# Shared expert weights reloaded in halves in a streaming encoder layer

## The chip, the cores and the metric

The kernel runs on one core of a Trainium2 chip. The metric is the device time of one execution in microseconds (us). TensorE does the matrix products; VectorE (DVE), ScalarE (ACT) and GpSimd (POOL) do elementwise work; SyncE (SP) issues transfers. SP, ACT and POOL each have a DMA queue of their own; the profile calls them q1, q10 and q0. All three are served by the same 16 DMA engines.

## The reference, cut to what matters

The program is one layer of a hybrid encoder over 1152 tokens of width 1024: an attention and a recurrent branch, a merge, and a mixture of experts. Only the experts matter here. A router gives every token two of 32 experts; an expert is two products to 512 columns, a gate, and one product back:

```python
def run(args):
    xb, e = args
    return (jax.nn.silu(xb @ wg[e]) * (xb @ wu[e])) @ wd[e]
```

The result is scaled by the router's weight and added to the token's row. All weights are float32: 1024 x 512 for `wg` and `wu`, 512 x 1024 for `wd`, 2 MB each, 6 MB per expert, 192 MB in all.

## The kernel before, in words

The stages run one after another: projection, recurrence, attention, merge with router, experts. The function `experts` works in 24 units. A unit is 128 rows: 96 slots of one expert of its own and 32 slots of an expert that three units share. Three units are a group; the eight groups go through eight shared experts.

TensorE multiplies four strips of 32 rows at once (`strips`, line 2325): three against the unit's own weights, the fourth against the shared ones. So each product of a unit (gate, up, down) needs two weight tiles, an own one and a shared one. The own tiles `eg`, `eu`, `ed` have two buffers each; the shared gate `fg` has two; the shared up `fu` and the shared down `fd` have one each.

TensorE's order in iteration u is written out by hand: gate of unit u, transposes of the hidden values of unit u-1 (line 2353), up of unit u, transposes of the rows of unit u+1 (line 2333), down of unit u-1. Gate and up run over 8 blocks k of the 1024 rows. Down runs first over columns 0 to 511 (c = 0, four blocks k), then over columns 512 to 1023 (c = 1).

Three engines issue the loads, each in program order behind its semaphore waits:

- SP loads the own tiles: `eg` two units ahead after each gate product (line 2164), `eu` two units ahead after each up product (line 2167), `ed` after each down product (line 2170).
- ACT loads the shared tiles once a group: `fg` in the middle unit (line 2239), `fu` when the third up product of the group is done (line 2247), `fd` when the third down product of the group is done (line 2250). ACT also computes the gate's function, copies `hT` out of the accumulator and scales the results to `ys`.
- POOL gathers the rows of each unit and adds the results to the outputs.

The first `fu` and `fd` are loaded by SP during the merge stage (lines 1842 and 1845). In memory a row of `wg` or `wu` in the layout `(p k) f` gives each partition 8 blocks of 512 numbers in one run of 16 KB; a row of `wd` gives each partition four blocks of 1024 numbers, again one run of 16 KB.

Of the kernel before, what the change touches and what calls it, by code (L numbers as in the profile page):

```python
# [33 lines left out]
P = 128  # L34
D = 1024
KC = D // P
# [14 lines left out]
FF = 512  # L51
# [21 lines left out]
def unit_experts(u):  # L73

    g, half, j = u // 6, u // 3 % 2, u % 3
    return 8 * ((g + 1) % NG) + 3 * half + j, 8 * g + 6 + half


def host_constants():
# [1628 lines left out]
def merge(nc, A, T, ps):  # L1708
# [4 lines left out]
    with ExitStack() as ctx:  # L1713
        m = Memory(nc, ctx)
# [93 lines left out]
        @block.sync  # L1808
        def _(sp):
            def gates(t):  # L1810
                if t >= 2:
                    sp.wait_ge(s_mg, 2 * t - 2)
                sp.dma_start(gt[:, t % 2, :, :, :], T.g_dram[t].rearrange("p (c g n) -> p c g n", c=2, g=2)).then_inc(s_gt[t % 2], 16)

            def inputs(t):
                if t >= RING:
                    sp.wait_ge(s_oh[t % RING], 16 * (t // RING))
                    sp.wait_ge(s_xo, t - RING + 1)
                    sp.wait_ge(s_xp, t - RING + 1)
                src = A.x_sample.rearrange("b s d -> (b s) d") if t == ST else A.x_prompt[0, t * P:(t + 1) * P, :]  # L1820
                sp.dma_start(hr[:, t % RING, :], src).then_inc(s_hr[t % RING], 16)

            for s in range(STEPS):
                if here(s + 1):
                    gates(s + 1)
                if here(s - 2):
                    sp.wait_ge(s_h, s - 1)
                    dst = A.y_sample.rearrange("b s d -> (b s) d") if s - 2 == ST else A.y_prompt[0, (s - 2) * P:(s - 1) * P, :]
                    sp.dma_start(dst, hr[:, (s - 2) % RING, :]).then_inc(s_oh[(s - 2) % RING], 16)
                if here(s):  # L1830
                    inputs(s)
                if here(s - 2):
                    sp.wait_ge(s_xo, s - 1)
                    sp.dma_start(T.x_dram[(s - 2) * P:(s - 1) * P, :], xo[:, :]).then_inc(s_ox, 16)
                if s == NT - 1:
                    sp.wait_ge(s_mg, 2 * NT)
                    e = unit_experts(1)[0]
                    sp.dma_start(T.eg[1][:, :, :], A.w_expert_gate[0, e].rearrange("(p k) f -> p k f", k=KC)).then_inc(T.s_eg[1], 16)
                    sp.dma_start(T.eu[1][:, :, :], A.w_expert_up[0, e].rearrange("(p k) f -> p k f", k=KC)).then_inc(T.s_eu[1], 16)
                    sp.dma_start(T.ed[1][:, :, :], A.w_expert_down[0, e].rearrange("(p k) f -> p k f", k=FF // P)).then_inc(T.s_ed[1], 16)  # L1840
                    sp.dma_start(T.fg[0][:, :, :], A.w_expert_gate[0, unit_experts(0)[1]].rearrange("(p k) f -> p k f", k=KC)).then_inc(T.s_fg[0], 16)
                    sp.dma_start(T.fu[:, :, :], A.w_expert_up[0, unit_experts(0)[1]].rearrange("(p k) f -> p k f", k=KC)).then_inc(T.s_fu, 16)
                if s == NT:
                    sp.wait_ge(s_po, NT)
                    sp.dma_start(T.fd[:, :, :], A.w_expert_down[0, unit_experts(0)[1]].rearrange("(p k) f -> p k f", k=FF // P)).then_inc(T.s_fd, 16)
            for n in range(RING):
                sp.wait_ge(s_oh[n], 16 * ((NT + RING - 1 - n) // RING))
            sp.wait_ge(s_ox, 16 * NT)
            sp.wait_ge(s_sc, 32 * NT)
            with nc.allow_non_contiguous_dma(reason="slot tables"):  # L1850
                own_slots(sp, 0, NG - 1)
                shared_slots(sp, 0)
# [264 lines left out]
def experts(nc, A, T, ps):  # L2117
# [3 lines left out]
    with ExitStack() as ctx:  # L2121
        m = Memory(nc, ctx)
# [22 lines left out]
        s_xc = m.sem("e_xc")  # L2145
        s_g = m.sem("e_g")
        s_u = m.sem("e_u")
        s_sg = m.sem("e_sg")
        s_h = m.sem("e_h")
        s_hp = m.sem("e_hp")  # L2150
# [8 lines left out]
        shared = lambda g: unit_experts(3 * g)[1]  # L2159
# [54 lines left out]
        @block.scalar  # L2214
        def _(act):
            act.preload_act_table_set("natural_log_exp_and_others")

            def product(u):
                act.wait_ge(s_d, u + 1)
                if u >= 2:  # L2220
                    act.wait_ge(s_add, 32 * (u - 1))
                for c in range(2):
                    act.activation(ys[:, u % 2, c * 512:c * 512 + 512], ps[2 + c][:, :], ACT.Copy, scale=T.slots[:, u, 1:2])  # L2223
                act.drain().then_inc(s_y, 1)

            for u in range(UNITS + 1):
                if here(u):
                    act.wait_ge(s_g, u + 1)
                    if u >= 1:
                        act.wait_ge(s_h, u)  # L2230
                    act.activation(act_[:, :], ps[0][:, :], ACT.Exp, scale=-1.0)
                    act.drain()
                    act.activation(act_[:, :], act_[:, :], ACT.Ln, bias=1.0)
                    act.drain()
                    act.activation(act_[:, :], act_[:, :], ACT.Exp, scale=-1.0).then_inc(s_sg, 1)
                g, j = u // 3, u % 3
                if j == 1 and 3 * g + 3 < UNITS:
                    e = shared(g + 1)
                    act.dma_start(T.fg[(g + 1) % 2][:, :, :], A.w_expert_gate[0, e].rearrange("(p k) f -> p k f", k=KC)).then_inc(T.s_fg[(g + 1) % 2], 16)
                if here(u - 1):  # L2240
                    act.wait_ge(s_hp, u)
                    if u >= 2:
                        act.wait_ge(s_d, u - 1)
                    act.copy(hT[:, :], ps[6][:, :]).then_inc(s_hc, 1)
                    if j == 2 and u + 1 < UNITS:
                        act.wait_ge(s_u, u + 1)
                        act.dma_start(T.fu[:, :, :], A.w_expert_up[0, shared(g + 1)].rearrange("(p k) f -> p k f", k=KC)).then_inc(T.s_fu, 16)
                    if j == 0 and u < UNITS:
                        act.wait_ge(s_d, u)
                        act.dma_start(T.fd[:, :, :], A.w_expert_down[0, shared(g)].rearrange("(p k) f -> p k f", k=FF // P)).then_inc(T.s_fd, 16)  # L2250
                    product(u - 1)

        @block.vector
# [67 lines left out]
        def _(pe):  # L2321
            def strips(bank, rows, mine, other, start, stop):
                for q in range(4):
                    c = slice(STRIP * q, STRIP * q + STRIP)
                    last = pe.matmul(bank[c, :], rows[:, c], mine if q < 3 else other, start=start, stop=stop)  # L2325
                return last
# [10 lines left out]
            for u in range(UNITS + 1):  # L2337
                g, n = u // 3, u % 2
                if here(u):
# [5 lines left out]
                    for k in range(KC):  # L2345
                        last = strips(ps[0], xsT[:, n, k * P:(k + 1) * P], T.eg[n][:, k, :], T.fg[g % 2][:, k, :], k == 0, k == KC - 1)
                    last.then_inc(s_g, 1)
                if here(u - 1):
# [3 lines left out]
                    for k in range(FF // P):  # L2352
                        last = pe.transpose(ps[6][:, k * P:(k + 1) * P], hid[:, k * P:(k + 1) * P], T.eye[:, :])  # L2353
                    last.then_inc(s_hp, 1)
                if here(u):
                    pe.wait_ge(T.s_eu[n], 16 * (u // 2 + 1))
                    pe.wait_ge(T.s_fu, 16 * (g + 1))
                    for k in range(KC):
                        last = strips(ps[1], xsT[:, n, k * P:(k + 1) * P], T.eu[n][:, k, :], T.fu[:, k, :], k == 0, k == KC - 1)
                    last.then_inc(s_u, 1)  # L2360
                if u == 0:
                    pe.matmul(ps[7][:, 0:NE], T.ones[:, :], T.cum[:, :], start=True, stop=True).then_inc(s_cnt, 1)
# [2 lines left out]
                if here(u - 1):  # L2365
                    g1, n1 = (u - 1) // 3, (u - 1) % 2
                    pe.wait_ge(s_hc, u)
                    pe.wait_ge(T.s_ed[n1], 16 * ((u - 1) // 2 + 1))
                    pe.wait_ge(T.s_fd, 16 * (g1 + 1))
                    if u >= 2:  # L2370
                        pe.wait_ge(s_y, u - 1)
                    for c in range(2):
                        cols = slice(c * 512, c * 512 + 512)
                        for k in range(FF // P):
                            last = strips(ps[2 + c], hT[:, k * P:(k + 1) * P], T.ed[n1][:, k, cols], T.fd[:, k, cols],
                                          k == 0, k == FF // P - 1)
                    last.then_inc(s_d, 1)


# [174 lines left out]
def program(nc, A):  # L2554
    with ExitStack() as ctx:
        T = Names()
        ps = [ctx.enter_context(nc.psum_tensor(f"ps{i}", [P, 512], F32)) for i in range(8)]
        m = Memory(nc, ctx)
# [24 lines left out]
        T.fu, T.fd = at("fu", w_shape, 100832), at("fd", d_shape, 117216)  # L2583
        T.s_eg, T.s_eu, T.s_ed = ([m.sem(f"e_{w}{n}") for n in range(2)] for w in ("wg", "wu", "wd"))
        T.s_fg = [m.sem(f"e_fg{n}") for n in range(2)]
        T.s_fu, T.s_fd = m.sem("e_fu"), m.sem("e_fd")
        T.s_slots = m.sem("e_slots")
        T.s_xs = [m.sem(f"e_xs{n}") for n in range(2)]
        T.s_add = m.sem("e_add")
# [18 lines left out]
        with ExitStack() as mix:  # L2608
            m = Memory(nc, mix)
# [3 lines left out]
            with ExitStack() as rec:  # L2613
                m = Memory(nc, rec)
# [84 lines left out]
```

## Time and profile before

| what | value |
|---|---|
| median of 3 runs | 1735.56 us (1735.11 to 1736.09) |
| the profiled execution | 1736.96 us, span 1735.1 us |
| TensorE (PE) busy | 1643.8 us, 95% of the span |
| expert stage | from about 1158 us to the end |
| 24 units: own `eg`, `eu`, `ed` loads by SP | 2048 KB each, median 20.2, 20.2, 20.9 us to landing |
| shared `fg`, `fd` loads by ACT, 7 each | 2048 KB each, median 18.3, 15.1 us to landing |

Busy time is an average over all stages; what the change touches lies in the last third. There TensorE and the DMA engines are both close to fully busy. A row of a wait names the engine and line that waited, what it waited for, the total, the count and the longest.

### The profile page before, as it was taken

The page shows a single profiled execution, that of the slowest core. Times are in us where ns is not written, and L with a number is a line of the kernel's source. Part 1 is how long each engine was busy: PE and PEld are TensorE (multiplying, and loading weights), DVE is VectorE, ACT ScalarE, POOL GpSimd, SP SyncE. Part 2 cuts the span into 40 slices and gives each one's busy share as a digit, 9 for nine tenths or more (in the row PEclk, how much of TensorE's full clock was granted, in tenths as well). Part 3 has the DMA queues.
Part 4 walks back from the last instruction along what each step waited for, and adds up shares of the span by engine and source line. Part 5 has one row for each costly group of instructions (what it writes and reads, how often), then busy time and mean ns, then how long its engine had stood idle before and what let it go on. Part 6 is the DMA issues. An engine that isn't in the chain of part 4 may idle for free. (4 is left out here: it accounts for less than half of the span.)

```text
span 1735.1 us, 26481 instructions
## 1 busy us (share of the span) xinstructions
PE 1643.8 (95%) x10427; PEld 774.6 (45%) x10427; DVE 502.4 (29%) x1163; ACT 485.9 (28%) x1146; POOL 206.2 (12%) x195
## 2 busy tenths in 40 slices
PE   7999999999998999999989999959999999999996
PEld 3545575555564455555444554523333333333332
DVE  2111145565635332332323333322111110111110
ACT  2255225545533444554101001101111111111111
POOL 0000002222231000000100000021111111111112
PEclk9999999999998999999999999969999999999999
DMA  4342121101158200102353321637999999999983
GB/s 147 110 123 94 64 85 30 38 36 36 37 179 279 73 31 32 58 30 88 126 199 128 123 97 61 267 114 307 371 398 397 402 397 399 406 394 364 407 313 76
DMA packets 84515, 317.42 MB, mean 183 GB/s; under 512 B 18040, under 2 KB 41552, under 8 KB 70816
## 3 DMA queue, kind: packets, MB, share of 16 engines
q1 hardware_dynamic: 65392, 235.67, 35.7%
q10 hardware_dynamic: 6192, 54.54, 7.7%
q0 software_dynamic: 12832, 25.84, 5.7%
q8 instruction: 70, 1.15, 0.3%
q14 instruction: 29, 0.24, 0.0%
HBM read 280.92 MB, written 56.56 MB: 194 GB/s over the span
## 5 line engine op out<-in xcount | busy, mean ns | idle before, releaser
L2325 PE MATMUL ps<-eu,xsT 128*32 128x512 f32 x1152 | 171.3, 599 | 7.0 <-DMA fu<-w_expert_up 6.9
L2325 PE MATMUL ps<-eg,xsT 128*32 128x512 f32 x1152 | 173.4, 604 | 4.6 <-DVE hid L2272 3.2
L2325 PE MATMUL ps<-ed,hT 128*32 128x512 f32 x1152 | 169.6, 594 | 4.3 <-DMA fd<-w_expert_down 2.6
L1578 PE MATMUL ps<-wg,xt 128*128 128x512 f32 x384 | 173.3, 599 | 0.0
L2325 PE MATMUL ps<-fg,xsT 128*32 128x512 f32 x384 | 173.0, 605 | 0.0
L2325 PE MATMUL ps<-fu,xsT 128*32 128x512 f32 x384 | 171.0, 599 | 0.0
L2325 PE MATMUL ps<-fd,hT 128*32 128x512 f32 x384 | 169.3, 594 | 0.0
L2260 DVE TENSOR_TENSOR xsT<-ps,wnT 128x512 f32<-128x512 f32 x48 | 30.9, 686 | 454.1 <-PE ps L2333 454.1
L2067 PE MATMUL ps<-wo,mgT 128*128 128x512 f32 x288 | 127.6, 596 | 8.1 <-DMA wo<-w_out 5.3
L2223 ACT ACTIVATE ys<-ps,slots 128x512 f32<-128x512 f32 x48 | 30.4, 684 | 323.9 <-PE ps L2325 276.8
L2051 PE MATMUL ps<-wb,wide 128*128 128x512 f32 x256 | 112.6, 593 | 1.9 <-PEq L1090 1.9
L1578 PEld LDWEIGHTS ps<-wg,xt 128*128 128x128 f32 x384 | 69.9, 190 | 83.1 <-issue 83.1
L2325 PEld LDWEIGHTS ps<-eg,xsT 128*32 128x32 f32 x1152 | 50.1, 112 | 120.1 <-issue 118.3
L2325 PEld LDWEIGHTS ps<-eu,xsT 128*32 128x32 f32 x1152 | 47.6, 111 | 111.5 <-issue 111.5
L276 PE MATMUL ps<-wide,wbuf 128*128 128x512 f32 (+1 forms) x288 | 96.5, 491 | 0.0
L2325 PEld LDWEIGHTS ps<-ed,hT 128*32 128x32 f32 x1152 | 46.9, 110 | 107.9 <-issue 106.1
L288 PE MATMUL ps<-wbuf,wide 128*128 128x512 f32 (+1 forms) x216 | 82.8, 534 | 3.5 <-DMA wbuf<-w_in 3.0
L2067 PEld LDWEIGHTS ps<-wo,mgT 128*128 128x128 f32 x288 | 53.4, 190 | 70.9 <-issue 64.9
L2198 POOL DMA_INDIRECT y_prompt<-ys,idx x24 | 38.1, 1586 | 334.9 <-DMA y_sample<-ys,l_idx 282.8
L2051 PEld LDWEIGHTS ps<-wb,wide 128*128 128x128 f32 x256 | 48.0, 190 | 58.9 <-issue 58.9
L968 PE MATMUL ps<-wgt,wide 128*128 128x512 f32 x144 | 70.0, 610 | 0.0
L958 PE MATMUL ps<-whg,wide 128*128 128x512 f32 x144 | 69.8, 617 | 0.0
(353 smaller groups left out, 2271.5 us busy)
## 6 DMA issues: line engine op xcount, KB each, us to landing
eg<-w_expert_gate SPq DMA_DIRECT2D x23, 2048.0 KB, 20.2
eu<-w_expert_up SPq DMA_DIRECT2D x23, 2048.0 KB, 20.2
ed<-w_expert_down SPq DMA_DIRECT2D x23, 2048.0 KB, 20.9
fg<-w_expert_gate ACTq DMA_DIRECT2D x7, 2048.0 KB, 18.3
fu<-w_expert_up ACTq DMA_DIRECT2D x7, 2048.0 KB
fd<-w_expert_down ACTq DMA_DIRECT2D x7, 2048.0 KB, 15.1
gt<-g_dram SPq DMA_DIRECT2D x9, 1024.0 KB, 6.0
g_dram<-gb SPq DMA_DIRECT2D x9, 768.0 KB, 3.3
```

The source lines that it names most:

```text
L276: last = pe.matmul(bank[:, 0:tn], w(k)[:, a * P:(a + 1) * P], T.xnT[:, k, t0:t0 + tn], start=(k == 0), stop=(k == KC - 1))
L288: last = pe.matmul(bank[0:rows(a), 0:n], T.xnT[:, k, c0:c1], w(k)[:, 0:n], start=(k == 0), stop=(k == KC - 1))
L958: mm = pe.matmul(psh[:, :], XK(b, k), whg[:, k, :], start=(k == 0), stop=(k == KC - 1))
L968: mm = pe.matmul(bank[:, :], XK(b, k), wgt[:, k, :], start=(k == 0), stop=(k == KC - 1))
L1578: mm = pe.matmul(ps[2 + (n + j) % 2][:, :], x, wg[j][:, k, :], start=(k == 0), stop=(k == KC - 1))
L2051: last = pe.matmul(ps[2 * c + g][:, :], T.mixT[:, t, kk * P:(kk + 1) * P], wb[c][:, kk, :], start=(k == 0), stop=(k == H - 1))
L2067: last = pe.matmul(ps[6 + c][:, :], mgT[:, k * P:(k + 1) * P], wo[:, k, c * 512:c * 512 + 512], start=(k == 0), stop=(k == KC - 1))
L2198: pool.indirect_dma_start(out=A.y_prompt[0], out_offset=bass.IndirectOffsetOnAxis(ap=T.idx[:, u:u + 1].bitcast(U32), axis=0), in_=ys[:, u ...
L2223: act.activation(ys[:, u % 2, c * 512:c * 512 + 512], ps[2 + c][:, :], ACT.Copy, scale=T.slots[:, u, 1:2])
L2260: last = dve.tensor_tensor(xsT[:, u % 2, c * 512:c * 512 + 512].rearrange("p (k n) -> p k n", n=P), ps[4 + c][:, :].rearrange("p (k n) -> ...
L2325: last = pe.matmul(bank[c, :], rows[:, c], mine if q < 3 else other, start=start, stop=stop)
```

## The change

`fu` and `fd` are loaded in halves, each with its own semaphore. For `fu` a half is four of the eight blocks k; for `fd` a half is one half of the columns. TensorE signals after the fourth block of up (`s_u0`) and after c = 0 of down (`s_d0`). ACT issues the first half of the next load behind that signal and the second half behind the signal that it waited for before. TensorE waits for the first half before block 0 (or c = 0) and for the second before block 4 (or c = 1). The sizes, the order of the products and the number of bytes stay.

```diff
+def shared_up(A, T, g, b):
+    k = slice(KC // 2 * b, KC // 2 * (b + 1))
+    return T.fu[:, k, :], A.w_expert_up[0, unit_experts(3 * g)[1]].rearrange("(p k) f -> p k f", k=KC)[:, k, :]
+def shared_down(A, T, g, b):
+    c = slice(512 * b, 512 * (b + 1))
+    return T.fd[:, :, c], A.w_expert_down[0, unit_experts(3 * g)[1]].rearrange("(p k) f -> p k f", k=FF // P)[:, :, c]
...
                     if j == 2 and u + 1 < UNITS:
+                        act.wait_ge(s_u0, u + 1)
+                        act.dma_start(*shared_up(A, T, g + 1, 0)).then_inc(T.s_fu[0], 16)
                         act.wait_ge(s_u, u + 1)
-                        act.dma_start(T.fu[:, :, :], A.w_expert_up[0, shared(g + 1)].rearrange("(p k) f -> p k f", k=KC)).then_inc(T.s_fu, 16)
+                        act.dma_start(*shared_up(A, T, g + 1, 1)).then_inc(T.s_fu[1], 16)
                     if j == 0 and u < UNITS:
+                        act.wait_ge(s_d0, u)
+                        act.dma_start(*shared_down(A, T, g, 0)).then_inc(T.s_fd[0], 16)
                         act.wait_ge(s_d, u)
-                        act.dma_start(T.fd[:, :, :], A.w_expert_down[0, shared(g)].rearrange("(p k) f -> p k f", k=FF // P)).then_inc(T.s_fd, 16)
+                        act.dma_start(*shared_down(A, T, g, 1)).then_inc(T.s_fd[1], 16)
...
-                    pe.wait_ge(T.s_fu, 16 * (g + 1))
                     for k in range(KC):
+                        if k % (KC // 2) == 0:
+                            pe.wait_ge(T.s_fu[k // (KC // 2)], 16 * (g + 1))
                         last = strips(ps[1], xsT[:, n, k * P:(k + 1) * P], T.eu[n][:, k, :], T.fu[:, k, :], k == 0, k == KC - 1)
+                        if k == KC // 2 - 1:
+                            last.then_inc(s_u0, 1)
...
-                    pe.wait_ge(T.s_fd, 16 * (g1 + 1))
                     for c in range(2):
+                        pe.wait_ge(T.s_fd[c], 16 * (g1 + 1))
                         cols = slice(c * 512, c * 512 + 512)
                         for k in range(FF // P):
                             last = strips(ps[2 + c], hT[:, k * P:(k + 1) * P], T.ed[n1][:, k, cols], T.fd[:, k, cols],
                                           k == 0, k == FF // P - 1)
+                        if c == 0:
+                            last.then_inc(s_d0, 1)
```

SP's first loads of `fu` and `fd` are split in the same way.

Where the order moves, first on ACT, before, in the first unit of a group, around the load of `fd`. A name behind "waits" is that of a semaphore's number, which an earlier stage may have named: `w_in0` is `s_d`, `w_in2` is `s_hp`, `w_in3` is `s_h`, `s_xt` is `s_g`, and `e_add` counts POOL's additions.

```order
L2231 ACTIVATE act__7016<-ps 128x512 [waits w_in3,s_xt]
L2233 ACTIVATE act__7016<-act__7016 128x512
L2235 ACTIVATE act__7016<-act__7016 128x512
L2244 COPY hT<-ps 128x512 [waits w_in0,w_in2]
L2250 DMA fd<-w_expert_down 128x4096 [waits w_in0]
L2223 ACTIVATE ys<-ps,slots 128x512 [waits e_add,w_in0]
L2223 ACTIVATE ys<-ps,slots 128x512
```

The same place on ACT after the change, with 16 lines more in the file; here `s_keep` is `s_d` and `w_in1` is the new `s_d0`.

```order
L2247 ACTIVATE act__7018<-ps 128x512 [waits x_in1,s_rstd]
L2249 ACTIVATE act__7018<-act__7018 128x512
L2251 ACTIVATE act__7018<-act__7018 128x512
L2260 COPY hT<-ps 128x512 [waits s_keep,x_in0]
L2268 DMA fd<-w_expert_down 128x4x512 [waits w_in1]
L2270 DMA fd<-w_expert_down 128x4x512 [waits s_keep]
L2239 ACTIVATE ys<-ps,slots 128x512 [waits e_add,s_keep]
L2239 ACTIVATE ys<-ps,slots 128x512
```

One load in one run of 4096 numbers per partition has become two, each of four runs of 512 numbers per partition. The place between the copy of `hT` and the scaling to `ys` is the same.

On TensorE before, from the transposes of a unit's rows into the down product; `e_fd` is the semaphore of `fd`, `e_wd0` that of `ed`, `w_in1` is `s_hc`.

```order
L2333 MATMUL ps<-eye,xs 128x128 x7
L2325 MATMUL ps<-ed_53,hT 32x512 [waits e_fd,e_wd0,w_in1]
L2325 MATMUL ps<-ed_53,hT 32x512 x2
L2325 MATMUL ps<-fd,hT 32x512
L2325 MATMUL ps<-ed_53,hT 32x512 x3
L2325 MATMUL ps<-fd,hT 32x512
```

The same place after; `e_fd0` and `e_fd1` are the semaphores of the halves.

```order
L2353 MATMUL ps<-eye,xs 128x128 x7
L2345 MATMUL ps<-ed_53,hT 32x512 [waits e_fd0,e_wd0,s_vec]
L2345 MATMUL ps<-ed_53,hT 32x512 x2
L2345 MATMUL ps<-fd,hT 32x512
L2345 MATMUL ps<-ed_53,hT 32x512 x3
L2345 MATMUL ps<-fd,hT 32x512
L2345 MATMUL ps<-ed_53,hT 32x512 x3
L2345 MATMUL ps<-fd,hT 32x512
L2345 MATMUL ps<-ed_53,hT 32x512 x3
L2345 MATMUL ps<-fd,hT 32x512
L2345 MATMUL ps<-ed_53,hT 32x512 [waits e_fd1]
L2345 MATMUL ps<-ed_53,hT 32x512 x2
```

The wait for the whole tile at the start of the product is now a wait for the first half, and a second wait stands in the middle. The order of the matmuls is the same.

## Rows read from the trace of the kernel before

**Rows 1.** Stretches: window, length, busy time (instructions) per engine, clock, DMA share, GB/s

```profile
1260.00:1327.00 67.00, 65.42 (x600) 22.51 (x596) 8.93 (x12) 9.68 (x17) 11.96 (x9) 1.00 1.00 395
...
1532.00:1604.00 72.00, 69.28 (x616) 22.84 (x612) 8.98 (x12) 10.78 (x18) 12.63 (x9) 0.98 0.98 386
```

**Rows 2.** Waits, 1100 us to the end: total us, times, longest us

```profile
PE ps L2325 <- DMA fu<-w_expert_up: 6.9, 4, 2.7
...
PE ps L2325 <- DMA fd<-w_expert_down: 2.6, 2, 1.6
```

**Rows 3.** Chain of work that ended last: start us, us, what

```profile
1313.04 1.02 PE ps L2333 x8
1314.06 13.87 PE ps L2325 x128
1327.93 0.59 PE ps L2353 x4
1328.52 7.00 PE ps L2325 x64
...
1388.62 16.26 DMA fd<-w_expert_down
...
1426.73 16.49 DMA fu<-w_expert_up
...
1520.56 13.87 PE ps L2325 x128
```

**Rows 4.** Line L2250, the seven loads of `fd` by ACT

```profile
DMA to landing us min/median/max: 14.0/15.1/16.7
```

**Rows 5.** Tile `eg`, its loads

```profile
DMA to landing us min/median/max: 8.5/20.0/27.9
```

**Rows 6.** Timeline of TensorE: start us, us of one, operation, [idle before]

```profile
1582.71 0.66 PE L2325 MATMUL ps<-eu,xsT 128*32 128x512 f32 x3 [2.72 <-DMA fu<-w_expert_up]
...
1583.14 1.08 PE L2325 MATMUL ps<-eu,xsT 128*32 128x512 f32 x3
```

**Rows 7.** Stretches, columns as in rows 1: two up products

```profile
1582.71:1591.41 8.70, 8.70 (x64) 2.82 (x64) 0.00 (x0) 0.00 (x0) 1.58 (x1) 0.80 0.88 365
...
1653.58:1660.58 7.00, 7.00 (x64) 2.36 (x64) 0.00 (x0) 0.30 (x1) 0.00 (x0) 1.00 1.03 427
```

**Rows 8.** Timeline of TensorE before the second of these products

```profile
1653.58 0.63 PE L2325 MATMUL ps<-eu,xsT 128*32 128x512 f32 x3 [1.65 <-DMA fu<-w_expert_up]
```

**Rows 9.** DMA queues, 870 to 872 us: packets, MB, share of 16 engines

```profile
q10 hardware_dynamic: 389, 0.77, 104.5%
```

**Rows 10.** DMA queues, 1260 to 1680 us

```profile
q1 hardware_dynamic: 7768, 113.15, 64.6%
q10 hardware_dynamic: 2625, 38.29, 21.6%
q0 software_dynamic: 7597, 13.97, 13.2%
```

**Rows 11.** DMA queues, 862 to 868 us

```profile
q1 hardware_dynamic: 306, 1.65, 66.7%
q10 hardware_dynamic: 306, 0.63, 27.0%
```

**Rows 12.** Timeline of SP, 1515 to 1545 us

```profile
1519.59 0.33 SPq L2167 DMA_DIRECT2D eu<-w_expert_up  x1
1527.63 0.33 SPq L2170 DMA_DIRECT2D ed<-w_expert_down  x1
1534.49 0.33 SPq L2164 DMA_DIRECT2D eg<-w_expert_gate  x1
1542.09 0.33 SPq L2167 DMA_DIRECT2D eu<-w_expert_up  x1
```

**Rows 13.** Timeline of ACT, 1515 to 1545 us

```profile
1527.63 0.36 ACTq L2250 DMA_DIRECT2D fd<-w_expert_down  x1
...
1535.88 0.33 ACTq L2239 DMA_DIRECT2D fg<-w_expert_gate  x1
```

More of the change, by code:

```diff
@@ L1841, in _ @@
                     sp.dma_start(T.fg[0][:, :, :], A.w_expert_gate[0, unit_experts(0)[1]].rearrange("(p k) f -> p k f", k=KC)).then_inc(T.s_fg[0], 16)
-                    sp.dma_start(T.fu[:, :, :], A.w_expert_up[0, unit_experts(0)[1]].rearrange("(p k) f -> p k f", k=KC)).then_inc(T.s_fu, 16)
+                    for b in range(2):
+                        sp.dma_start(*shared_up(A, T, 0, b)).then_inc(T.s_fu[b], 16)
                 if s == NT:
                     sp.wait_ge(s_po, NT)
-                    sp.dma_start(T.fd[:, :, :], A.w_expert_down[0, unit_experts(0)[1]].rearrange("(p k) f -> p k f", k=FF // P)).then_inc(T.s_fd, 16)
+                    for b in range(2):
+                        sp.dma_start(*shared_down(A, T, 0, b)).then_inc(T.s_fd[b], 16)
             for n in range(RING):
@@ L2147, in experts @@
         s_u = m.sem("e_u")
+        s_u0 = m.sem("e_u0")
+        s_d0 = m.sem("e_d0")
         s_sg = m.sem("e_sg")
@@ L2585, in program @@
         T.s_fg = [m.sem(f"e_fg{n}") for n in range(2)]
-        T.s_fu, T.s_fd = m.sem("e_fu"), m.sem("e_fd")
+        T.s_fu, T.s_fd = ([m.sem(f"e_{w}{n}") for n in range(2)] for w in ("fu", "fd"))
         T.s_slots = m.sem("e_slots")
```

## The prediction

> **What bounds the kernel now.** I read the expert stage alone, since nothing before it changes but three load instructions. First the table of stretches, one for each group of three units [rows 1]: TensorE is busy for 65 to 69 of every 67 to 72 us, and the sixteen DMA engines are busy for all of it (share 0.98 to 1.01 in six stretches, of which two stand there). So the stage has two limits almost level: TensorE sets the end, and the DMA engines have nothing to spare. Then the waits [rows 2]: in the expert stage TensorE waits 6.9 us for `fu` in four places and 2.6 us for `fd` in two. Waits for the own experts' weights do not occur. Third the chain of waits [rows 3]: a unit without a wait is 13.87 (down and gate) + 0.59 + 7.00 + 1.02 = 22.48 us, and a load of `fd` or `fu` stands on the chain for about 16.3 to 16.5 us where it is late.
>
> Why the shared loads are the late ones: a shared load is issued when the last product on the old weights ends, and the next product on that buffer starts 1.02 + 13.87 + 0.59 us = 15.5 us later for up (and, with one product of up in place of one of down, the same for down). `fd` lands 14.0 to 16.7 us after its issue [rows 4]. The own loads land up to 27.9 us after theirs [rows 5] and are never late, because they have two units.
>
> **The change part by part.**
>
> *What it removes.* The 9.5 us of waits [rows 2], if each half has 3.5 us more, half of a 7.0 us product. One wait, of 2.72 us [rows 6], was followed by matmuls of 1.08 us in place of 0.60: the granted clock of the next 8.70 us averages 0.80, part of it at 1.2 instead of 2.4 GHz, against 1.00 over a 7.00 us product elsewhere [rows 7], though that product too came after a wait, of 1.65 us [rows 8]. So the longest wait costs 1.7 us more. Removed at most: 9.5 + 1.7 = 11.2 us.
>
> *`fu` in halves.* A half is four of the eight blocks of a row, which lie together: 128 pieces of 8 KB. Both halves together are 16 pieces per DMA engine where there were 8 of 16 KB, and the first half starts 3.5 us earlier. I take these waits as gone; by the bounds below the second half has 3.5 us in hand even if it takes its 16 turns one by one.
>
> *`fd` in halves.* This is the part that decides. A half is 512 of 1024 columns of each of four rows, so its pieces are no longer 16 KB in one run but 512 runs of 2 KB: 32 per engine and half, 64 for both, where there were 8. The cost of moving them is small: 389 packets of 2 KB in a stretch of 2 us at 104.5% of 16 engines [rows 9] is 0.086 us each, 64 of them 5.5 us, against 8 packets of 16 KB. Those cost 0.62 us: 38.29 MB in 21.6% of 16 x 420 us is 2337 packets in 1452 us of engine time [rows 10]. So 5.5 against 5.0 us.
>
> The price is in the turns. In the merge stage the ACT queue (q10) loaded `wo` in 2 KB packets while the SP queue (q1) moved larger ones, 5.4 KB on average. Over 6 us, with the engines busy throughout, both moved exactly 306 packets, 0.63 MB against 1.65 MB [rows 11]. Each engine gives the queues one packet in turn, whatever its size. Today a shared load is 8 turns against 8 SP packets of the same size. After the change `fd` needs 64 turns, and every SP packet that stands there in the meantime goes first.
>
> The Trainium skill ("DMA: Bandwidth & Descriptors", section "Queues, rings and completion order") has it otherwise: an engine switches queues only after a whole packet of typically 9 to 17 descriptors. If the 2 KB pieces went 16 to a turn, a half would need two turns and be in time; that is the first rival. The equal counts speak against it.
>
> Now one reload of `fd`. Let t = 0 be the end of the first half of the last down product, when the first half of `fd` is issued. The second half is wanted one unit later, at t = 22.5 us. For the reload whose down product starts at 1520.56 [rows 3], t = 0 is 1524.1. The SP queue was given [rows 12] `eu` at t = -4.5, `ed` at +3.5, `eg` at +10.4 and `eu` at +18.0: four loads, 8 packets per engine each, 32 x 0.62 = 19.8 us. The 64 small packets take 5.5 us, and POOL's queue (q0) takes 13.2% of the time [rows 10], 3.0 us in 22.5. Sum 28.3 us. With 64 turns to take, none of the 32 SP packets can be passed. The 3.5 us that a load of 5.0 us takes beyond its packets (shortest 8.5 us [rows 5]) lies partly at the start, where SP's packets fill it, and partly at the end; I add 1.2 us, a third. The second half lands at t = 29.5: TensorE waits 7.0 us in the middle of the down product.
>
> Bounds: if `eu` at -4.5 is already through, 24 packets, the wait is 2.0 us. If the SP queue is a load behind, as landings of 20 us and more against 8.5 show [rows 5], it is 12.0 us. I stay in the middle, since a wait also stops SP's issues and lets its backlog shrink. The wait is longer than 2.72 us, so the clock should fall each time: 1.7 us, bounded by 0 and twice that. The reloads number seven; the last meets an SP queue that has only two loads left to give, so six count.
>
> Sum: 6 x (7.0 + 1.7) = 52.2 us added, 11.2 removed, net +41.0. The profiled execution took 1736.96 us; that gives 1778.0. It stands 1.4 us above the median of the runs, so against the median I say **1776.6, rounded to 1776**.
>
> *The rest.* 24 waits more on `fu[1]` and 24 on `fd[1]` stand inside products; where they are met they should cost nothing: a boundary between two products with four waits (down to gate) lies inside the 13.87 us for two products of about 6.9. Each at 0.1 us would be 4.8 us. On ACT the first wait stands behind the copy of `hT`, and `ys` follows the second DMA as it followed the only one, so nothing is held up that was not. The load of `fg`, 8.25 us behind `fd` in the same queue [rows 13], comes later, but is wanted only two units on. SP's first loads of both buffers are issued before the stage begins; I count nothing for them.
>
> **The rivals.**
>
> *The halves arrive in time.* An engine takes several 2 KB packets of one queue before it turns; from four a turn on, 16 turns x 0.62 + 5.5 + 3.0 + 1.2 = 19.6 us, under 22.5. Then all 11.2 us are gained: 1735.6 - 11.2 = 1724.4. For it: the skill's rule, and the DMA engines' total work hardly grows. Against it: 306 to 306. 9%.
>
> *The SP queue keeps its backlog.* The wait is the upper bound, 12.0 us, with the clock: 6 x 13.7 - 11.2 = +71, 1807. For it: DMA share 1.00 in every group. Against it: during a wait the engines work on and SP issues nothing. 12%.
>
> *The waits only move.* 24 packets, 2.0 us each, no loss of clock: 12 added, 11.2 removed, 1736. For it: 24 is what is issued within the unit. Against it: the fourth load is issued 4.5 us before, and needs 8.5 alone. 6%.
>
> **How the numbers follow.** My case has 73%, with waits of 4 to 9 us: 6 x (4.0 + 1.7) - 11.2 = +23 and 6 x (9.0 + 1.7) - 11.2 = +53, that is 1758 to 1789. The range of 1740 to 1800 leaves out the first rival, the third, and part of the second. A difference under 0.2% cannot be told from none here. Faster 0.09 is the first rival; within 0.2%, 0.06, the third; slower 0.85.
>
> **What would show it.** In the profile after: two DMA issues of 1024 KB each for `fu` and `fd`; TensorE waiting for `fd` some six times, 5 to 9 us each, between the eighth and ninth group of four matmuls of a down product, not at its start; no waits for `fu`; q10 with some 7 x 1024 packets of 2 KB; a granted clock under 1.00 after each wait; landings of own loads shorter than now, and a DMA share under 1.00 in the groups. The forecast is wrong if the second half lands under 19 us after its issue, or if SP's packets do not go first.

## The result, and the profile after

The changed kernel takes 1778.16 us (median of 4 runs, 1776.5 to 1784.56) against 1735.34 us; the ratio is 1.025 with a 95% interval of 1.0228 to 1.0272. 1776 was forecast. The profiled execution has a span of 1776.8 us against 1735.1, 41.7 us more.

First the table of stretches of the kernel after, columns as in [rows 1], one reload of `fd` in each:

```profile
1270.00:1341.00 71.00, 64.55 (x568) 20.43 (x569) 8.96 (x12) 10.79 (x18) 12.63 (x9) 0.95 0.94 361
...
1413.00:1491.00 78.00, 70.35 (x616) 22.13 (x612) 8.94 (x12) 10.79 (x18) 12.63 (x9) 0.93 0.93 355
```

A stretch of three units takes 71 to 78 us where it took 67 to 72, the granted clock is 0.93 to 0.98 in the six stretches (before 0.98 to 1.00), and the DMA engines, fully busy before, now have pauses: their share is 0.93 to 0.96 in five of the six. Then TensorE's waits in the expert stage (total, times, longest), which stand against [rows 2]:

```profile
PE ps L2345 <- DMA fd<-w_expert_down: 35.7, 6, 7.7
```

No wait for `fu` is left; six waits for `fd` have come. The timeline of TensorE shows where one stands, between the eighth and the ninth group of four matmuls of a down product:

```profile
1421.49 0.61 PE L2345 MATMUL ps<-ed,hT 128*32 128x512 f32 x3
1421.51 0.59 PE L2345 MATMUL ps<-fd,hT 128*32 128x512 f32 x1
1429.76 1.07 PE L2345 MATMUL ps<-ed,hT 128*32 128x512 f32 x3 [7.65 <-DMA fd<-w_expert_down]
1429.78 1.06 PE L2345 MATMUL ps<-fd,hT 128*32 128x512 f32 x1
```

The matmul before the wait takes 0.61 us, the one behind it 1.07. The row of the stretch behind the wait, columns as in [rows 1], has a granted clock of 0.55:

```profile
1429.76:1436.01 6.25, 6.25 (x34) 1.50 (x37) 0.00 (x0) 0.00 (x0) 0.00 (x0) 0.55 0.28 115
```

After 7.65 us of idling the clock has fallen to its lower level, 1.2 of 2.4 GHz. What that costs stands in the chain of waits, whose `x96` rows are the rest of a down product and the next gate product:

```profile
1255.36 25.39 DMA fd<-w_expert_down
1280.80 12.68 PE ps L2345 x96
...
1331.64 21.06 DMA fd<-w_expert_down
1352.74 12.20 PE ps L2345 x96
...
1403.12 26.60 DMA fd<-w_expert_down
1429.76 13.29 PE ps L2345 x96
...
1481.21 25.23 DMA fd<-w_expert_down
1506.48 12.48 PE ps L2345 x96
...
1557.13 26.08 DMA fd<-w_expert_down
1583.25 13.34 PE ps L2345 x96
...
1634.76 24.98 DMA fd<-w_expert_down
1659.78 12.63 PE ps L2345 x96
```

Without a fall of the clock 96 such matmuls take 10.51 us (a row of the third experiment below). The six rows add up to 76.62 us, so the clock costs 13.6 us, 2.3 on average and 1.7 to 2.8 each.

Who is late is told by the landings of `fd`'s first half, its second half, `fu`'s second half, and the own tile `eg`, in this order:

```profile
DMA to landing us min/median/max: 7.5/7.8/13.1
DMA to landing us min/median/max: 14.7/25.2/26.6
DMA to landing us min/median/max: 12.8/13.9/16.8
DMA to landing us min/median/max: 8.5/10.6/12.1
```

The first half of `fd` passes quickly, the second takes 25 us, and the own `eg` loads, which took 20.0 [rows 5], take 10.6: their queue is no longer behind. The DMA queues in two stretches of one reload show how this comes about, first 1403 to 1405 us, then 1407 to 1411 us (packets, MB, share of 16 engines):

```profile
q10 hardware_dynamic: 323, 0.66, 87.9%
q0 software_dynamic: 36, 0.09, 11.4%
q1 hardware_dynamic: 2, 0.00, 0.1%
...
q1 hardware_dynamic: 84, 1.38, 86.2%
q10 hardware_dynamic: 82, 0.17, 11.3%
```

While SP's queue is empty, the ACT queue moves 323 packets of 2 KB in 2 us. As soon as SP has packets of 16 KB, it moves 82 in 4 us, against 84 of SP's. One packet each, in turn, though SP's are eight times as large. The totals alone would also fit longer turns of equal length on both queues. But in each single microsecond from 1407 to 1411 SP's and ACT's counts are 22 and 17, 21 and 23, 20 and 22, 21 and 20. Until 1409.98 SP's queue held only `ed`, eight packets per engine, about 5 us of work that all engines got at about the same time; had an engine taken them in one turn, ACT's packets would have stopped meanwhile.

### The profile page after: what moved, and what is told of

It reads as the page before. It is cut to its first block, busy times and chain, and to the rows that moved or that the text cites. A ratio compares the mean times of both kernels' runs of the same rounds, so it can differ in the third digit from the quotient of the medians.

```text
span 1776.8 us, 26497 instructions
## 1 busy us (share of the span) xinstructions
PE 1660.9 (93%) x10427; PEld 771.9 (43%) x10427; DVE 502.4 (28%) x1163; ACT 486.0 (27%) x1146; POOL 206.2 (12%) x195
## 4 chain that ended last, share of the span: by engine, by line
PE 38%; DMA 10%; issue 2%; POOL 0%; DVE 0%; POOLq 0%; ACTq 0%; ACT 0%; DVEq 0%
PE ps L2345 23%; DMA fd<-w_expert_down 8%; PE ps L2081 6%; PE ps L2065 5%; DMA wo<-w_out 1%; PE ps L2353 1%; PE ps L2119 1%; PE ps L2373 1%; PE ps L2095 0%; PE ps L2104 0%; POOL tab L1886 0%; DMA xs<-x_dram,idx 0%; POOLq L2480 0%; DMA tab<-o_pair,o_dest 0%; DVE o_lg L1985 0%
## 5 line engine op out<-in xcount | busy, mean ns | idle before, releaser
L2345 PE MATMUL ps<-ed,hT 128*32 128x512 f32 x1152 | 184.4, 633 | 37.2 <-DMA fd<-w_expert_down 35.7
L2345 PE MATMUL ps<-fd,hT 128*32 128x512 f32 x384 | 184.0, 633 | 0.0
L288 PEld LDWEIGHTS ps<-wide,wbuf 128*128 128x128 f32 x288 | 48.6, 190 | 46.7 <-issue 46.7
## 6 DMA issues: line engine op xcount, KB each, us to landing
fu<-w_expert_up ACTq DMA_DIRECT2D x14, 1024.0 KB, 12.5
fd<-w_expert_down ACTq DMA_DIRECT2D x14, 1024.0 KB, 13.9
```

The lines of the kernel that those rows point to most:

```text
L288: last = pe.matmul(bank[:, 0:tn], w(k)[:, a * P:(a + 1) * P], T.xnT[:, k, t0:t0 + tn], start=(k == 0), stop=(k == KC - 1))
```

## The experiments

Theory A is that of the prediction: the DMA engines serve the queues one packet in turn, so the size of a queue's packets sets its share, and `fd`'s 2 KB pieces lose. Theory B is that splitting as such costs: more loads on ACT, a wait inside a product, a second landing. Theory C is that 2 KB pieces are slow in themselves.

**`fu` in halves alone.**

```diff
 # as the change for fu; fd as before
-                        act.wait_ge(s_d0, u)
-                        act.dma_start(*shared_down(A, T, g, 0)).then_inc(T.s_fd[0], 16)
                         act.wait_ge(s_d, u)
-                        act.dma_start(*shared_down(A, T, g, 1)).then_inc(T.s_fd[1], 16)
+                        act.dma_start(T.fd[:, :, :], A.w_expert_down[0, shared(g)].rearrange("(p k) f -> p k f", k=FF // P)).then_inc(T.s_fd, 16)
```

> The change for fu alone; fd is loaded whole as before. Theory A (the DMA engines serve the queues one packet in turn, and the 2 KB pieces of fd cost 64 turns): fu's halves are 8 KB pieces and arrive in time, so the waits for fu (6.9 us) and the fall of the clock behind the longest (1.7 us) go, those for fd (2.6 us) stay: about 1727 us (1722 to 1731). Theory B (splitting as such costs: more loads on ACT, a wait in the middle of a product, a second landing): slower than before by up to half of what the change lost, 1736 to 1757 us.

Measured 1732.56 us, ratio 0.9987 (0.9977 to 0.9997). The gain is about 2.5 us, smaller than theory A's 8 and outside its range, but with the sign that theory B rules out. TensorE's waits:

```profile
PE ps L2341 <- DMA fd<-w_expert_down: 2.9, 4, 0.9
...
PE ps L2341 <- DMA fu<-w_expert_up: 0.5, 1, 0.5
```

The waits are as expected. The smaller gain lies with the kernel before, as far as one more profile of it shows: taken again, below, it has 6.5 us of waits for the shared tiles in place of 9.5, and no fall of the clock behind them. Against the 3.4 us here that is 3.1 us, close to the gain.

**`fd` in halves alone.** The other half of the change: `fu` is loaded whole as before.

> The change for fd alone; fu is loaded whole as before. Theory A: six waits of 6 to 8 us for the second half of fd with a fall of the clock after each, as after the change; the SP queue then has no backlog, so fu, though whole, is hardly late: 1775 to 1788 us. Theory B: about half the loss, 1750 to 1762 us.

Measured 1786.0 us, ratio 1.0294 (1.0271 to 1.0316). `fd` alone carries the loss, with seven waits in place of six, and `fu`, though whole, is never waited for:

```profile
PE ps L2341 <- DMA fd<-w_expert_down: 42.8, 7, 7.8
```

**`fd` in halves by rows.** The same number of loads, signals and waits, with pieces of 8 KB. To free a half after half of the down product, the blocks k go outside and the columns inside.

```diff
-    c = slice(512 * b, 512 * (b + 1))
-    return T.fd[:, :, c], ...[:, :, c]
+    k = slice(FF // P // 2 * b, FF // P // 2 * (b + 1))
+    return T.fd[:, k, :], ...[:, k, :]
...
-                    for c in range(2):
-                        pe.wait_ge(T.s_fd[c], 16 * (g1 + 1))
-                        cols = slice(c * 512, c * 512 + 512)
-                        for k in range(FF // P):
+                    for k in range(FF // P):
+                        if k % 2 == 0:
+                            pe.wait_ge(T.s_fd[k // 2], 16 * (g1 + 1))
+                        for c in range(2):
+                            cols = slice(c * 512, c * 512 + 512)
                             last = strips(ps[2 + c], ...)
-                        if c == 0:
+                        if k == 1:
                             last.then_inc(s_d0, 1)
```

> Both tiles in halves as after the change, with the same number of loads, signals and waits, but a half of fd is two of the four rows per partition (128 runs of 8 KB) and the down product runs over the blocks k outside and the columns inside, so that a half is free after half of the product. Theory A: 16 turns of 8 KB instead of 64 of 2 KB; 16 x 0.62 + 5.0 + 3.0 + 1.2 = 19.1 us after the first issue, wanted at 22.5: no waits for fd or fu, about 1724 us (1720 to 1731). Theory B: as slow as after the change, 1770 to 1785 us.

Measured 1728.88 us, ratio 0.9964 (0.9951 to 0.9978): theory B falls, since all that it names is still there. The new order of the product costs nothing by itself: 96 matmuls take 10.51 us, as 64 take 7.00 [rows 7]. Waits and one piece of the chain:

```profile
PE ps L2345 <- DMA fd<-w_expert_down: 0.9, 1, 0.9
PE ps L2345 <- DMA fu<-w_expert_up: 0.5, 1, 0.5
```

```profile
1594.16 19.82 DMA fd<-w_expert_down
1614.03 10.51 PE ps L2345 x96
```

**The old load cut by columns.** No half is released or waited for early; one load becomes two, and the pieces change.

```diff
                         act.wait_ge(s_d, u)
-                        act.dma_start(T.fd[:, :, :], ...).then_inc(T.s_fd, 16)
+                        for c in range(2):
+                            act.dma_start(T.fd[:, :, 512 * c:512 * c + 512], ...[:, :, 512 * c:512 * c + 512]).then_inc(T.s_fd, 16)
...
-                    pe.wait_ge(T.s_fd, 16 * (g1 + 1))
+                    pe.wait_ge(T.s_fd, 32 * (g1 + 1))
```

> The kernel before, with the load of fd issued where it was, but as two loads of half the columns each (2 KB pieces) and waited for as a whole. No half is released or waited for early. Theory A: 64 turns; 24 SP packets of 0.62 us issued meanwhile + 5.5 + 2.9 + 2.3 at the start + 1.2 = 26.8 us, wanted after 15.5: waits of 11 us at the start of a down product, six or seven, with 2 us of clock each: 1805 to 1825 us. Theory B: as before, 1734 to 1740 us.

Measured 1816.36 us, ratio 1.0469 (1.0449 to 1.0489). Landing was worked out as 26.8 us; the chain has it between 26.25 and 27.19 in the six reloads beside SP's loads. Seven waits come to 74.1 us:

```profile
1255.35 27.02 DMA fd<-w_expert_down
...
1337.97 26.25 DMA fd<-w_expert_down
```

**The old load cut by rows.** The same with `T.fd[:, 2 * c:2 * c + 2, :]`, pieces of 8 KB.

> As the experiment that cut the load of fd by columns, issued where it was and waited for as a whole, but cut by rows: two loads of two rows per partition, pieces of 8 KB. Theory A: 16 turns instead of 8 or 64. 16 x 0.62 for the SP packets that go between, 16 x 0.31 for its own, 2.0 for POOL's, 2.3 at the start, 1.2 at the end: 20.4 us, wanted after 15.5: six or seven waits of 3 to 5 us, partly with a fall of the clock: 1750 to 1770 us. Theory B (two loads in place of one cost): the same as with the cut by columns, 1816 us; if only pieces under some size cost: as before, 1735.

Measured 1772.53 us, ratio 1.0223 (1.0176 to 1.0269), just above theory A's range (two runs, 1769.5 and 1775.6); the landing, worked out as 20.4, is 19.0 to 21.4:

```profile
1250.93 21.39 DMA fd<-w_expert_down
...
1401.11 20.69 DMA fd<-w_expert_down
```

Six waits came to 33.1 us, 5.5 each where 3 to 5 had been expected. With 8, 16 and 64 turns the same bytes, issued at the same place, give 1735, 1772.5 and 1816 us. The last two have the same number of loads, so the number of loads is not what sets them apart.

**The halves on SP's queue.** The changed kernel; ACT's two loads of `fd` and their waits go to SP, in front of the load of `ed`.

```diff
+                if j == 0 and u >= 1:
+                    sp.wait_ge(s_d0, u)
+                    sp.dma_start(*shared_down(A, T, g, 0)).then_inc(T.s_fd[0], 16)
+                    sp.wait_ge(s_d, u)
+                    sp.dma_start(*shared_down(A, T, g, 1)).then_inc(T.s_fd[1], 16)
                 if u >= 1 and u + 1 < UNITS:
                     sp.wait_ge(s_d, u)
```

> The changed kernel with the two halves of fd issued by SP, in front of the load of ed, not by ACT: the same 2 KB pieces in the queue of the large packets, so that they take their place in line and no turns against them. Theory A: the second half lands when what stands ahead in SP's queue is through: eu (5.0), the first half (2.75), its own 2.75, POOL's share and at most one load of fg in turn, some 15 to 20 us after t = 0, or later by what SP's queue is behind; waits of 0 to 3 us: 1725 to 1755 us. Theory C (2 KB pieces are slow in themselves): as after the change, 1775 us or more.

Measured 1746.49 us, ratio 1.0071 (1.0048 to 1.0094), in theory A's range. The 2 KB pieces are the same, and 32 us of the loss are gone: theory C falls as the main cause. What is left are four waits in the later reloads, when SP's own queue is behind (its `eg` lands up to 26.2 us after issue):

```profile
PE ps L2345 <- DMA fd<-w_expert_down: 11.7, 4, 5.2
```

**Own loads in small pieces too.** The changed kernel, and SP's `ed` cut by columns like `fd`.

```diff
-                sp.dma_start(dst[:, :, :], A.w_expert_down[0, e]...).then_inc(sem, 16)
+                for c in range(2):
+                    sp.dma_start(dst[:, :, 512 * c:512 * c + 512], A.w_expert_down[0, e]...[:, :, 512 * c:512 * c + 512]).then_inc(sem, 16)
```

> The changed kernel with the own loads ed cut by columns as well, two loads of 2 KB pieces each on SP's queue: more small packets and more engine time (24 x 0.5 us). Theory A: while fd takes its 64 turns, SP takes 64 turns too, of which only 8 or 16 are of 16 KB and the rest of 2 KB; fd is through by 16 x 0.62 + 48 x 0.086 + 5.5 + 3.0 + 1.2 = 23.7 us at most, wanted at 22.5: the waits nearly go, 1728 to 1750 us, faster than the change though it moves more small pieces. Theory C: slower than the change, 1785 us or more.

Measured 1755.81 us, ratio 1.0126 (1.0097 to 1.0155): 22 us faster than the change, though the 24 loads of `ed` are now in 2 KB pieces too. Theory C says the opposite. Theory A has the sign and misses the size by 6 us: nine waits with 20.4 us are left, up to 4.3 us each. Four of them are for the first half, which lands 19.9 to 21.7 us after its issue in these reloads: SP's queue is behind again (`eg` lands after 22.0 us, median, against 10.6 after the change), and the working left that out.

```profile
PE ps L2348 <- DMA fd<-w_expert_down: 20.4, 9, 4.3
```

**The kernel before, once more.**

> The kernel before, once more with a profile, to see whether the 3.4 us by which the expert stage starts later in the profile after belong to the change: if the stage starts at 1162 us again, they do; if it starts at 1165 us or so, they are a spread of the stages ahead.

One run, 1733.44 us. Its waits in the expert stage:

```profile
PE ps L2325 <- DMA fu<-w_expert_up: 5.1, 5, 1.8
...
PE ps L2325 <- DMA fd<-w_expert_down: 1.4, 3, 0.7
```

The first gate and up products of the stage, in the kernel before as first profiled, before once more, and after:

```profile
1161.65 16.45 PE ps L2325 x128
```

```profile
1164.04 15.49 PE ps L2325 x128
```

```profile
1166.08 15.45 PE ps L2345 x128
```

From one execution to the next the kernel before by itself starts these products 2.4 us later and ends them 1.4 us later (1179.53 against 1178.10). After the change they end at 1181.53, 3.4 us later than in the first profile. So 1.4 of the 3.4 us need not be the change's; whether the other 2.0 us are, one profile each does not say.

**The shared loads untouched, the own ones cut.** If the size of the packets sets the share, SP's loads in 8 KB pieces should free `fu` and `fd` with no half at all.

```diff
+                for k in halves(KC):
-                sp.dma_start(dst[:, :, :], ...).then_inc(sem, 16)
+                    sp.dma_start(dst[:, k, :], ...[:, k, :]).then_inc(sem, 16)
 # so for eg, eu and ed; TensorE waits for 32 in place of 16
```

> The kernel before with the shared loads untouched (2 MB whole, 16 KB pieces, issued and waited for as before); instead the own loads on SP's queue are cut in two by rows, 8 KB pieces. Theory A (one packet in turn): each of the 8 turns of a shared load now lets 0.31 us of SP's go ahead in place of 0.62: 8 x (0.62 + 0.31) + 1.6 for POOL + 2.3 + 1.2 = 12.5 us, wanted after 15.5. The waits for fu and fd go though nothing of them was changed; own loads land later, which two units cover unless SP's queue falls over 15 us more behind: 1724 to 1731 us. If the turns were by bytes, nothing would change: 1735 us; if more loads cost: slower.

Measured 1737.44 us, ratio 1.0 (0.9991 to 1.0009). The mechanism is as theory A has it: no wait for `fu` or `fd` is left, and `fd` lands 11.0 to 13.9 us after its issue (12.5 worked out) where it took up to 16.7 [rows 4]. The time is not: the own loads take its place. Their landing, here of `eg`, and TensorE's waits:

```profile
DMA to landing us min/median/max: 5.2/18.6/42.7
```

```profile
PE ps L2339 <- issue: 7.4, 4, 3.8
...
PE ps L2339 <- DMA eu<-w_expert_up: 1.0, 1, 1.0
```

```profile
1626.17 0.63 PE L2339 MATMUL ps<-eg,xsT 128*32 128x512 f32 x3 [3.81 <-issue]
```

`eg` is issued after a gate product and wanted two units later less that product, 2 x 22.48 - 6.98 = 38.0 us; 42.7 is too late. The profile names no transfer for these four waits ("issue"); that they are for own loads is read from place and landing. Two stand before gate products and two before down products. The longest of each kind end 0.1 us after an own load has landed: 1626.17 after a half of `eg` (1626.08, 42.7 us after its issue) and 1544.33 after a half of `ed` (1544.24, 40.6 us). For the two short ones, 1.3 and 0.2 us, no landing fits so closely.

**Both.** Halves by rows, and the own loads cut as well.

> The halves of fd by rows and of fu by blocks, with the own loads cut in 8 KB pieces too. Theory A: equal turns again, 3.5 us more for each half: 16 x 0.62 + 3.0 + 2.3 + 1.2 = 16.4 us after the first issue, wanted at 22.5; no waits for fu or fd at all: 1723 to 1729 us, not told apart from the run with the halves by rows alone unless own loads come late.

Measured 1736.64 us, ratio 1.0005 (0.9997 to 1.0014), out of the range: again no wait for a shared tile, and again waits for own loads, one before a down product (a half of `ed` lands 40.7 us after its issue) and one before a gate product (a half of `eg`, 41.4 us).

```profile
PE ps L2359 <- issue: 7.0, 2, 3.8
```

**The halves by rows again.**

> The halves by rows once more beside the other two, on the same chip: 1729 us again (1727 to 1732).

Measured 1729.28 us beside the last two, ratio 0.9956 (0.9943 to 0.9968). This version is faster than both kernels: 6 to 7 us (0.4%) under before, 49 us under the change.

## Why the prediction was right, and where its parts were off

*The waits removed.* 11.2 us were forecast. `fu` is not waited for after the change, and its second half lands at most 16.8 us after issue, as the 3.5 us in hand allow. The run with `fu`'s halves alone gained about 2.5 us, not 8: the 11.2 us came from one execution, and the second profile of the kernel before has 6.5 us of waits and no loss of clock.

*The turns.* This was the step that the forecast stood on, and it holds: 84 packets to 82 in the stretch above, as 306 to 306 in the merge stage [rows 11], and near equal in every single microsecond of that stretch. Four experiments separate it from the other theories: the same splitting with 8 KB pieces is fast, the same pieces without early release are slowest, the same pieces in SP's queue are nearly harmless, and more small pieces on SP's side help. The Trainium skill ("DMA: Bandwidth & Descriptors", section "Queues, rings and completion order") says that an engine drains a whole packet, typically about 9 to 17 descriptors, from one queue before it switches. These runs show turns of one: the counts by the microsecond above, and landings of 20.4 and 26.8 us that were worked out with one packet to a turn and measured as 19.0 to 21.4 and 26.3 to 27.2.

*The size of a wait.* 7.0 us were forecast; 35.7 / 6 = 6.0 were measured, between 2.1 and 7.7. But the sum behind the 7.0 had its parts wrong. It had all 64 turns stand against 32 packets of SP, from t = 0 on. In fact most of the first half passes while SP's queue is empty and lands in 7.8 us (median), so that only the second half's 32 turns meet SP's packets. And SP has three loads to give in that time, not four, as its timeline shows for the second half issued at 1403.12:

```profile
1395.09 0.33 SPq L2183 DMA_DIRECT2D eu<-w_expert_up  x1
1403.11 0.33 SPq L2186 DMA_DIRECT2D ed<-w_expert_down  x1
1409.98 0.33 SPq L2180 DMA_DIRECT2D eg<-w_expert_gate  x1
1417.57 0.33 SPq L2183 DMA_DIRECT2D eu<-w_expert_up  x1
```

The first of these, the `eu` of t = -4.5, has landed by 1403.89, and in the other five reloads too its like has landed within 1.5 us of the second half's issue. Worked out again from its own issue, with 24 packets: 2.3 us until SP's first packet, 24 x 0.62 = 14.9, 32 x 0.086 = 2.8, 3.0 for POOL and 1.2 at the end make 24.2 us, against 25.0 to 26.6 measured in five of the six reloads; the 1 to 2 us left are not explained. Issued at t = 3.5 it lands by this sum at t = 27.7, where the forecast had 29.5. So a load of 5.0 us that was through and a first half of 2.8 us counted too much, and a start 3.5 + 2.3 us too early counted too little: the errors nearly cancel, and that the size came out so near is in part luck. The condition of the forecast's lower bound, 24 packets, came true; its 2.0 us did not. The second of the six reloads is the odd one, landing after 21.1 us, with a wait of 2.1 us; why was not tried.

*The clock.* 1.7 us were forecast for each wait, 2.3 measured: the wait of 7.65 us above cost 13.29 - 10.51 = 2.8 us, where the 2.72 us of [rows 6] cost 1.7.

*The sum.* 52.2 us added were forecast, 35.7 + 13.6 = 49.3 found. Less 11.2 that is 38.1; of the 41.7 us between the two spans, 3.6 us remain, about the 3.4 us by which the stage's first products end later. The net of 41.0 us was forecast better than its parts: the waits are 6.3 us smaller, the clock costs 3.4 us more, and the later start, which no part had, adds the rest. That they make up for each other is luck. (The forecast's 1776.6 would have rounded to 1777.)

*The rivals.* Halves that arrive in time: they do with 8 KB pieces, and not with 2 KB. A backlog that stays: it went, `eg` lands in 10.6 us. Waits that only move: not in the change, but in the last experiments.

## What to carry to other kernels

Halving a load in order to release and refill a buffer earlier gained 0.4% here when the halves kept long runs in memory, and lost 2.5% when they did not: cut along the dimension that leaves each partition's piece whole, and turn the loop round so that the product frees that half first. Where two queues compete on busy DMA engines, count packets per engine and queue, not bytes: in these runs a load in small pieces beside one in large pieces waits for one of the large ones at each of its own. And where the engines are full, giving one queue more takes it from another, whose cover has to be checked first.

## What the runs showed of the hardware that had not been expected

The spread between the 16 engines. In the trace each engine reports its own part of a load as landed: of the second half issued at 1403.12 the first part lands at 1416.54, the last at 1429.71. The load is through only with its slowest engine. With 82 packets of 2 KB in 4 us an engine takes about 5, so the 32 of a half would take it 25 us; yet in stretches where SP's queue is empty the same queue moves 323 in 2 us, some 20 per engine. As SP has only 24 packets per engine to give, at least eight of the 32 go when none of SP's stands there. A transfer in many small pieces would then end when the last engine's competing queue runs dry, and the wait of TensorE, which stops SP's issues, would help to end it. That fits SP's last load in that time, whose parts land between 1427.82 and 1432.24, but it is argued: no run tests it.
